# Joining the ends of a state-space scan to its neighbours, and advancing operands of three other stages

## The diff under test

- Stage one (`gu0`): the product that sums the squares for the norm is issued behind the second k tile of the second unit instead of the sixth.
- Advance: B's turning and the B*C products are issued one group at a time inside the last projection of C and the first projections of x and z; dt is turned inside a projection of C. z's tile of a head step is projected one step earlier, so x and z units now alternate from the first on.
- End of the scan: TensorE starts the output projection inside the last head step, with the y tiles in a new order, the first eight being those that are normed and split by then. Six of their low and high parts are made in head steps 11 to 14. The other tiles follow in groups of four for both of the first two output tiles.
- Keys and values: the split of the fourth weight unit goes behind the gains of x, and the normed operands of the next feed-forward's block scheme are made between the projections; one of its operands is split earlier.
- Attention: keys and values are turned inside the first query projection; the sampled keys' own products go last, behind the cached ones, with the low part of the last output tile ahead of them.

```diff
+EARLY = (0, 1, 2, 4, 5, 6, 9, 10)
+Y_ORDER = EARLY + tuple(t for t in range(NX) if t not in EARLY)
+SCALED = (0, 1, 2, 3, 4, 5, 6, 7, 9, 10, 8, 11)
+SPLIT_IN = {11: (0,), 12: (1,), 13: (2, 3), 14: (4, 5)}
...
-                    if norm_after is not None and k == 5:
+                    if norm_after is not None and k == (5 if norm_after else 1):
...
                 for c in range(2 * GROUPS):
                     pe.wait_ge(evicted, TILE["bc"] + c + 1)
-                    unit(PLAN["bc"] + c, 0, NK, (c + 1) % 2, tiles_of(xhi), tiles_of(xlo), 0, True, True)
+                    half_unit(PLAN["bc"] + c, 0, (c + 1) % 2, 0)
+                    if c == 6:
+                        turn_dt()
+                    if c == 7:
+                        b_c_product(0)
+                    half_unit(PLAN["bc"] + c, 0, (c + 1) % 2, 1)
...
+            def b_c_product(g):
+                pe.wait_ge(conv_done, 2 * (GROUPS + g) + 2)
+                if g == 1:
+                    pe.wait_ge(cum_kept, 5)
+                if g:
+                    pe.wait_ge(b_kept, 2 * g)
+                    pe.wait_ge(cb_kept, 2 * g)
+                for c in range(NC):
+                    pe.transpose(bank[5][:, c * L:(c + 1) * L], BT[:, g, c * L:(c + 1) * L], ident)
+                pe.transpose(bank[6][0:S, 0:P], BT[:, g, SEQ:T], ident).then_inc(b_turned, 1)
+                for c in range(NC):
+                    cols = slice(c * L, (c + 1) * L)
+                    pe.matmul(bank[7][:, cols], BT[:, g, cols], CT[:, g, cols], start=True, stop=True)
+                pe.wait_ge(dt_kept, 2)
+                pe.matmul(bank[4][0:S, 0:S], BT[:, g, SEQ:T], CT[:, g, SEQ:T], start=True, stop=True).then_inc(cb_done, 1)
...
                     if more:
-                        pe.wait_ge(evicted, m + 2 * p + 3)
-                        half_unit(n + 1, 2 * p, 0, 0)
-                    if stats is not None:
-                        pe.wait_ge(ss_final, p)
-                        group_sum(stats, 3)
-                    if first:
-                        half_unit(n + 1, 0, 0, 1)
+                        pe.wait_ge(evicted, m + 2 * p + 4)
+                        half_unit(n + 2, 2 * p, 0, 0)
                     turn_x(p, first)
-                    if more and not first:
-                        half_unit(n + 1, 2 * p, 0, 1)
-                    if not more:
-                        pe.wait_ge(evicted, m + 2 * p + 3)
-                        half_unit(n + 1, 2 * p, 0, 0)
+                    if more:
+                        half_unit(n + 2, 2 * p, 0, 1)
+                    else:
+                        pe.wait_ge(evicted, TILE["out"] + 2)
+                        out_products(0, 0, 4)
                     states(p, g)
                     if more:
-                        pe.wait_ge(evicted, m + 2 * p + 4)
-                        half_unit(n + 2, 2 * p, 0, 0)
-                        turn_states(p)
-                        half_unit(n + 2, 2 * p, 0, 1)
+                        pe.wait_ge(evicted, m + 2 * p + 5)
+                        half_unit(n + 3, 2 * p, 0, 0)
                     else:
-                        half_unit(n + 1, 2 * p, 0, 1)
-                        turn_states(p)
+                        out_products(0, 4, 6)
+                    turn_states(p)
+                    if more:
+                        half_unit(n + 3, 2 * p, 0, 1)
                     outputs(p, g)
+                    if stats is not None:
+                        pe.wait_ge(ss_final, p + 1)
+                        group_sum(stats, 3)
+                cumulate()
                 pe.wait_ge(evicted, m)
                 half_unit(n, 0, 1, 0)
+                b_c_product(1)
                 half_unit(n, 0, 1, 1)
-                turn_dt()
-                b_c_products()
+                pe.wait_ge(evicted, m + 1)
+                half_unit(n + 1, 0, 0, 0)
+                b_c_product(2)
+                half_unit(n + 1, 0, 0, 1)
+                b_c_product(3)
                 for p in range(NX):
                     body(p, p // 4, first=p == 0, more=p < NX - 1, stats=p // 4 - 1 if p in (5, 9, 13) else None)
+            def out_products(d, first, end):
+                n = PLAN["out"] + 2 * (first // NK) + d
+                pe.wait_ge(weights_lo, n + 1)
+                for i in range(first, end):
+                    pe.wait_ge(y_lo, i + 1)
+                    t, cols = Y_ORDER[i], slice(i % NK * P, (i % NK + 1) * P)
+                    for a, (wt, y) in enumerate(((whi, yhi), (whi, ylo), (wlo, yhi))):
+                        for half in range(2):
+                            last = pe.matmul(acc[:, 2 * d + half, 0:HALF], wt[n % 2][:, cols],
+                                             y[:, t, half * HALF:(half + 1) * HALF],
+                                             start=i == 0 and a == 0, stop=i == NX - 1 and a == 2)
+                if end % NK == 0:
+                    last.then_inc(units_done, 1)
...
             def mixer_out():
-                pe.wait_ge(evicted, TILE["out"] + 2)
-                residual("out", [NK, NK], tiles_of(yhi), tiles_of(ylo), y_lo, 0, kwise=True)
+                out_products(0, 6, 8)
+                pe.wait_ge(y_step, 5 * NX - 2)
+                pe.wait_ge(ss_final, NX)
+                out_products(1, 0, 6)
+                group_sum(GROUPS - 1, 6)
+                out_products(1, 6, 8)
+                out_products(0, 8, 12)
+                out_products(1, 8, 12)
+                out_products(0, 12, 16)
+                out_products(1, 12, 16)
+                residual("out", [NK, NK], lambda k: yhi[:, Y_ORDER[k], :], lambda k: ylo[:, Y_ORDER[k], :], y_lo, 0, kwise=True)
...
             def turn_keys_values():
+                pe.wait_ge(evicted, TILE["q"] + 2)
                 for c in range(2):
...
-                         middle=(lambda: weigh_values(j - 2, kp)) if values else None)
+                         middle=turn_keys_values if first else (lambda: weigh_values(j - 2, kp)) if values else None)
                     if first:
-                        turn_keys_values()
                         pe.wait_ge(kv_kept, 3)
                     else:
...
+                b_high(B22)
+                if not with_norm:
+                    b_high(T4)
                 plain_silu(2)
...
+            def high_part(i):
+                t = Y_ORDER[i]
+                act.wait_ge(ssd_done, 12 if i < 8 else NX)
+                act.wait_ge(yn_ready, SCALED.index(t) + 1 if t < 12 else t + 1)
+                if i in (6, 7):
+                    act.wait_ge(gsum_step, 14)
+                act.activation(yhi[:, t, :], yall[:, t, :], ACT.Copy, scale=column(G_GATE, t)).then_inc(y_hi, 1)
...
-                for c in range(4):
+                for c in range(3):
                     split_hi(n + c + 2, 0)
                 for k in range(NK):
                     if k < NK - 1:
                     else:
                         act.wait_ge(units_done, n + 4)
                     gained(k, gain)
+                split_hi(n + 5, 0)
...
+                if with_norm:
+                    b_high(T4)
                 act.wait_ge(units_done, n + 2 * PLAIN)
                 raw_wait(act, n + 2 * PLAIN + 1)
...
+                        evict_z(j)
+                    else:
+                        normed_y(10, GROUPS - 2, 9)
+                        low_part(6)
+                        low_part(7)
+                    gated(p, more)
                     if more:
-                        weighted(p + 1, False)
-                        split_lo(n + 4, 2 * p)
+                        weighted(j, False)
+                        split_lo(n + 5, 2 * p)
+                        for i in SPLIT_IN.get(p, ()):
+                            low_part(i)
...
             def key_value(gain, q):
                 n, m = PLAN["kv"], TILE["kv"]
                 rms(NORM["kv"])
-                for c in range(4):
+                def keep(c):
                     dve.wait_ge(units_done, n + c + 1)
                     dve.tensor_tensor(halves(KVT[:, c, :]), out_of((m + c) % 2), halves(rstd[:]), ALU.mult).then_inc(evicted, 1)
+                for c in range(3):
+                    keep(c)
                     split_lo(n + c + 2, 0)
+                    if c < 2:
+                        for k in range(4 * c, 4 * c + 4):
+                            normed(k, gain)
                 for k in range(NK):
                     gained_lo(k, gain, q)
+                keep(3)
+                split_lo(n + 5, 0)
...
             def weigh_samples():
                 pe.wait_ge(vsam_loaded, 16)
-                pe.wait_ge(spn_ready, 1)
...
                 for b in range(DEC_BATCH):
                     pe.wait_ge(spt_ready, b // 4 + 1)
...
+                pe.wait_ge(spn_ready, 1)
+                for kv in range(KVH):
...
                 sample_weights()
+                out_lo(NK - 1)
                 spread_new()
-                out_lo(NK - 1)
```

(140 more changed lines are left out.)

154 lines of the change are left out of this document (61 added, 93 removed).

## What the kernel has to compute

```python
for layer in range(2):
    if layer == 1:
        kv = rmsnorm(x, kv_norm) @ w_kv                    # keys and values, shared
    x = x + 0.5 * swiglu(rmsnorm(x, ffn1_norm[layer]), ...)
    h = rmsnorm(x, mix_norm[layer])
    x = x + (mamba2_mixer(h) if layer == 0 else attention(h @ w_q, kv) @ w_o)
    x = x + 0.5 * swiglu(rmsnorm(x, ffn2_norm[layer]), ...)
y = rmsnorm(x, final_norm)

def mamba2_mixer(h):
    z, xbc, dt = split(h @ w_in)
    x, B, C = silu(conv4(xbc))                             # 16 tiles of x, 4 of B, 4 of C
    y = ssd_scan(x, softplus(dt), -exp(a_log), B, C) + d_skip * x
    y = y * silu(z)
    y = y * rsqrt(mean(y * y over each of 4 groups)) * gate_norm
    return y @ w_out
```

## Where the time went without the edit

| what | value |
|---|---|
| time before, median of 3 (lowest, highest) | 2341.2 us (2339.0, 2342.65) |
| profiled execution: its time, its span | 2346.55 us, 2344.5 us |
| TensorE busy | 2275.5 us (97%) |
| VectorE, ScalarE, GpSimd busy | 1679.2, 1036.7, 353.0 us |
| mean granted TensorE clock | 0.987 |
| mixer's advance (B, C, cumulated sums) ends, head steps begin | about 509 us |
| one head step, interval from start to start, most of them | 19.35 us |
| last head step's outputs, start of the output projection | 818.2 us, 827.4 us |
| busy TensorE and clock, 800 to 820 us | 16.79 us, 0.91 |

### One profiled run, no edit

One profiled execution on the slowest core, in us unless ns is written; L12 is line 12 of the kernel. 1 busy time (PEld: TensorE's weight loads), 2 busy tenths in 40 slices (PEclk: granted clock), 3 DMA queues, 4 the chain that ended last, 5 costly groups with the idle time before them and its releaser, 6 DMA issues.

```text
span 2344.5 us, 45856 instructions
## 1 busy us (share of the span) xinstructions
PE 2275.5 (97%) x17252; PEld 2215.4 (94%) x17252; DVE 1679.2 (72%) x2620; ACT 1036.7 (44%) x1800; POOL 353.0 (15%) x311
## 2 busy tenths in 40 slices
PE   9999999989999989999999999999999999999997
PEld 8999999978888889999999999999998899999996
DVE  7999933668889863899972379998336759999622
ACT  5444522445665542544442244445226625444412
POOL 0000021214454422000001100000113240000011
PEclk9999999999999999999999999999999999999998
DMA  3222222325455422222222222222223122222222
GB/s 137 90 89 89 81 99 89 130 88 169 160 168 168 142 82 90 85 95 89 90 84 91 86 81 90 93 104 74 91 88 97 37 86 77 89 89 95 84 90 76
DMA packets 63604, 230.50 MB, mean 98 GB/s; under 512 B 7360, under 2 KB 7488, under 8 KB 63344
## 3 DMA queue, kind: packets, MB, share of 16 engines
q1 hardware_dynamic: 52560, 187.72, 23.1%
q0 software_dynamic: 10656, 41.04, 5.5%
q10 hardware_dynamic: 288, 0.37, 0.0%
HBM read 216.51 MB, written 14.56 MB: 99 GB/s over the span
## 4 chain that ended last, share of the span: by engine, by line
PE 75%; DVE 13%; ACT 5%; issue 5%; DVEq 1%; DMA 1%; POOLq 0%; ACTq 0%; SPq 0%; POOL 0%
PE psum L498 38%; PE psum L574 24%; PE psum L537 8%; DVE part L1503 2%; DVE wlo L1475 1%; DVE opraw_own L1465 1%; DVE opraw L1465 1%; DVE cacc L1682 1%; ACT hhi L1035 1%; PE psum L734 1%; PE psum L729 1%; DVE hloB L1498 1%; PE psum L844 1%; DVE wlo L1433 1%; ACT whi L1023 1%
## 5 line engine op out<-in xcount | busy, mean ns | idle before, releaser
L1433 DVE TENSOR_TENSOR wlo<-wraw,whi 128x1024 fp32r<-128x1024 f32 x197 | 272.1, 1381 | 322.6 <-ACT whi L999 318.1
L999 ACT ACTIVATE whi<-wraw 128x1024 fp32r<-128x1024 f32 x189 | 199.9, 1058 | 576.9 <-PE psum L498 553.1
L574 PE MATMUL psum<-Blo,whi 128*128 128x288 f32 x1216 | 363.0, 298 | 0.0
L574 PE MATMUL psum<-Bhi,wlo 128*128 128x288 f32 x1216 | 360.5, 296 | 0.0
L574 PE MATMUL psum<-Bhi,whi 128*128 128x288 f32 x1216 | 358.8, 295 | 0.0
L498 PE MATMUL psum<-hhi,whi 128*128 128x288 f32 x1408 | 303.8, 297 | 1.6 <-issue 1.3
L498 PE MATMUL psum<-hhi,wlo 128*128 128x288 f32 x1408 | 302.7, 296 | 0.0
L574 PE MATMUL psum<-Bhi,ophi_own 128*128 128x288 f32 x912 | 270.6, 297 | 11.6 <-DVE part L1503 7.6
L574 PE MATMUL psum<-Blo,ophi_own 128*128 128x288 f32 x912 | 268.9, 295 | 0.0
L574 PE MATMUL psum<-Bhi,oplo_own 128*128 128x288 f32 x912 | 268.2, 294 | 0.0
L574 PEld LDWEIGHTS psum<-Bhi,whi 128*128 128x128 f32 x1216 | 229.6, 189 | 0.0
(11 more groups left out here) (313 smaller groups left out, 5057.4 us busy)
## 6 DMA issues: line engine op xcount, KB each, us to landing
wraw<-w SPq DMA_DIRECT2D x349, 512.0 KB, 3.4
A<-cum_rows POOLq DMA_DIRECT2D x16, 576.0 KB, 3.9
h0s<-ssm_state POOLq DMA_DIRECT2D x16, 512.0 KB, 4.8
h0T<-ssm_state_t POOLq DMA_DIRECT2D x16, 512.0 KB, 5.1
ssm_s<-h0s POOLq DMA_DIRECT2D x16, 512.0 KB, 3.8
x<-x_in SPq DMA_DIRECT2D x8, 288.0 KB, 6.9
y<-ybuf SPq DMA_DIRECT2D x8, 288.0 KB, 2.7
kv_kept<-cache_kv POOLq DMA_DIRECT2D x1, 1920.0 KB, 8.6
```

The source lines that it names most:

```text
L574: last = pe.matmul(of_p[p], wt[:, cols], m[:, p, k, :], start=k == 0 and i == 0, stop=k == NK // 2 - 1 and i == 2)
L999: act.activation(whi[n % 2][:], wraw[RAW[n]][:], ACT.Copy).then_inc(weights_hi, 1)
L1433: dve.tensor_tensor(wlo[n % 2][:], wraw[RAW[n]][:], whi[n % 2][:].bitcast(F32), ALU.subtract).then_inc(weights_lo, 1)
```

## On the chip

The kernel now needs 1.4% less time.

The kernel after takes 2306.93 us (median of 4 runs, 2306.09 to 2309.39) against 2341.29 us before. The ratio is 0.9856, with a 95% interval of 0.9839 to 0.9873: 34.4 us less. The prediction said 2313 us, 2301 to 2327.

A forecast was written before the change was run, and what follows sets the result against it. The prediction took TensorE to bound the kernel, busy for 97% of the span. Its terms summed to 9 + 11 + 12 - 4 = 28 us, so 2341.2 - 28 = 2313 us, range 2301 to 2327 us.

The forecast's parts named there:

- TensorE bounds the kernel and its work stays the same: Whole kernel: TensorE is busy for 97% of the span; only its idle time and lower-clock stretches can be won.
- The advance loses 11.3 us and 9 of them go: Advance into the heads: 6.8 us idle and 4.5 us of clock; interleaving B and C products with projections wins 9.
- The scan's end gives 11 of 16.2 us: Scan's end: of 16.2 us idle and clock, about 11 go, as the output projection has eight y tiles ready.
- VectorE's added work takes 4 us back: Last head steps: six low parts fall into four steps where VectorE is already busy, charged at 4 us.
- 9 + 11 - 4 = 16 us for the mixer: Mixer: the advance's 9 us plus the scan's end's 11 us, less 4 us for VectorE's added work.
- Single waits give 12 us: Waits before the feed-forward behind keys/values, turned keys, stage one, attention's last output tile: 4, 3, 3, 2 us, 12 together.
- The x and z order changes nothing in a usual step: Usual head step: TensorE is busy for 19.79 of 20 us, so the new x and z order gains nothing.
- The way to a slower kernel: Head steps: late z eviction or gate costs 15 steps some 3 us each, 2354 us; chance of over 0.2% slower 0.04.

## Review

### Why the prediction was right

The main cause of the measured 34.4 us is that TensorE no longer stands still at the joints between stages, and that this pays twice. In the traces TensorE's idle time fell from 69.0 to 49.5 us, and its busy time from 2275.5 to 2258.1 us, because stretches at half of full speed (1.2 instead of 2.4 GHz) no longer follow the waits. By the clocks of all runs, whose mean spans differ by 35.1 us, 18.3 us are waits and 16.8 us are clock. That the second half hangs on the gaps and not on the order was shown by filling the gaps of the kernel before with products that nobody reads: 2342.8 us became 2331.4 us with the order untouched, and the clock's cost fell from 27.8 to 10.5 us, as low as in the kernel after. The first half, the waits, is read from the traces.

The Trainium skill says in "TensorE: Matmul & The Clock Gate", section "HAM oscillation — how this bites in real kernels", that waits between groups of matmuls let the clock be throttled again, so that the next group starts cold. The traces agree: 0.54 of full clock from 510 to 520 us behind a wait of 3.9 us before, and 1.00 there with the gap filled.

```profile
PE psum L729 <- DVE xdd L1784: 3.9, 1, 3.9
510.00:520.00 10.00, 10.00 (x42) 0.54 0.37 140
```

- **TensorE bounds the kernel and its work stays the same.** Right. Both kernels have 17252 matmuls, and TensorE is busy for 97% and 98% of the span.
- **The advance loses 11.3 us and 9 of them go.** Right. The last product of the first head step began at 525.7 us before and at 519.6 after. Of the 6.1 us, 3.9 came from stage one, and the kernel after has projected one unit of 6.4 us more by then, so the advance gives 8.6 us, and 9.4 to 10.3 in the four other traces that have the same advance. The advance was not undone alone.
- **The scan's end gives 11 of 16.2 us.** Too much. From the last but one head step's last products to the third norm product it took 135.0 us before and 121.7 after (121.6 in three other traces). Of these 13.3 us, 6.4 are the unit that is projected earlier now, so the end gives 6.9 us. Part of the 16.2 us was counted twice: the sum added 6.0 us of idle TensorE and 5.2 us of lowered clock between 820 and 840 us, but the clock was at 0.50 through at least 4 us in which TensorE stood idle. The cause named was the right one in the main: with the early output products moved back behind the last head step, the kernel took 2311.2 instead of 2306.9 us, and this stretch 127.5 us instead of 121.7, 3.6 of it slower products and 2.2 waiting.
- **VectorE's added work takes 4 us back.** It took nothing back that the traces show. The four head steps that hold the six low parts took 80.6 us together, and 80.8 before. From the first head step to the last but one the kernel after needs 276.8 us and the kernel before 277.6.
- **So 9 + 11 - 4 = 16 us for the mixer.** The sum is right partly by luck, as the errors of its last two terms cancel. The stretch is 16.3 us shorter: 8.6, 0.8 and 6.9. With the mixer's part of the change alone the kernel took 2324.7 us, 18.0 less, with an uncertainty of about 4.
- **Single waits give 12 us.** The start gave 3.9 us (3 predicted), and keys and values with their feed-forward about 6.7 (4 predicted): 4.7 of waiting, of which one wait held 3.3, and 2.0 of lowered clock. For attention 5 us were predicted; with its parts undone the kernel took 2311.6 us, 4.7 more. Its wait for turned keys did not go away, as the prediction assumed, but became one of the same 2.3 us for the query's eviction. What went is the wait of 2.0 us for the last low part and the lowered clock behind it.
- **The x and z order changes nothing in a usual step.** Right: TensorE is busy for 19.79 of 20 us on both sides. The way to a slower kernel, a z eviction that comes late, would have shown in the wait for `yall`; that went from 3.3 us to 2.3.
- **Not foreseen:** the second and the last feed-forward are 1.2 and 1.1 us shorter. The change reorders their operands' high and low parts, which the prediction did not price. This holds in every trace: the second took 396.4 or 396.5 us in the four kernels with that order and 397.6 or 397.7 in the four without it. In the second one a wait of 0.8 us in the block scheme is gone.

The forecast was 6 us short of the result. By the traces, 2.3 us lie in these two feed-forwards, 2.7 in keys and values, and 0.9 in the start. The mixer (by the traces) and attention (with its parts undone) came out within 0.3 us of their sums, the mixer by two errors that cancel.

### What to carry to other kernels

On an engine that is 97% busy, price a wait at its length and at the half-speed stretch that may follow it; here the two were of one size, 18.3 and 16.8 us. Where the clock falls while the engine still waits, count that stretch once: it is idle time and not both. When products can be moved into a gap without shortening the chain, they can still be worth it for the clock, and unread products of the right length show beforehand how much that is. Read such a term over several runs and between borders that do not move against the work: one trace of each kernel gave 9.4 us for a part that was worth 4.7.

### What was not expected of the hardware

Waits of 2.0 and 2.3 us were enough to bring the clock down in some executions: before, it was 0.91 from 1760 to 1780 us with the 2.3 us wait, and 1.00 over the same wait in the kernel with the attention parts undone.

A product of two float32 operands, 128x128 by 128x288, is two instructions in the trace and takes 0.485 us, while the kernel's own split products take 0.133 us each (24 in 3.19 us).

VectorE was slowed beside GpSimd in the head steps. The adding of a head's outputs on VectorE has this spread in the kernel after (min/median/max in ns), and beside its slow case stand an addition and a product of GpSimd, in the timeline (start, length):

```profile
L1864 DVE TENSOR_TENSOR sqsum<-sqsum,yo x16: 626/645/2291, 521.5 to 814.2; 128x448 f32<-128x448 f32 x16
```

```profile
656.54 1.45 POOL L2212 TENSOR_TENSOR gsum<-gsum,yall 128x576 f32<-128x576 f32 x1
...
657.59 2.28 DVE L1864 TENSOR_TENSOR sqsum<-sqsum,yo 128x448 f32<-128x448 f32 x1
657.95 1.42 POOL L2206 TENSOR_TENSOR yall<-yall,gsum 128x576 f32<-128x576 f32 x1
```

The same addition took 2.28 us instead of 0.645 and ended 0.5 us after GpSimd's second one had. The Trainium skill's "SBUF — State Buffer", section "SBUF: two separate sides", has a VectorE operation with two SBUF inputs and a GpSimd operation exclude each other for whole instructions; these rows agree, as both operands lie in SBUF.

This reaches TensorE where it hits a step with little slack. The step from 655.6 us in the kernel after, in which this addition and the product behind it were slow, took 20.9 us, with a wait of 1.3 us for `xdd`. The same step had the addition at 0.64 us in the kernel with attention's two waits filled, whose mixer is the same: it took 19.6 us, without that wait. Four steps later it was 21.4 us with the slow addition and 19.6 in the two traces in which it took 0.7 us. The step from 695.9 us had a slow addition too and took 19.9 us, as it did with a fast one in the kernel with the mixer's part alone.
